# Seven block products for eight in the down projection of a feed-forward stage, with the rests of the activation blocks on VectorE

**Trace summary.** One profiled execution on the slowest core, in us unless ns is written; L12 is line 12 of the kernel. 1 busy time (PEld: TensorE's weight loads), 2 busy tenths in 40 slices (PEclk: granted clock), 3 DMA queues, 4 the chain that ended last, 5 costly groups with the idle time before them and its releaser, 6 DMA issues. The chain is left out here.

```text
span 1471.1 us, 25013 instructions; the slowest of 8 cores (1461.2 to 1471.1 us)
## 1 busy us (share of the span) xinstructions
PE 1402.9 (95%) x10120; PEld 1360.0 (92%) x10120; DVE 760.8 (52%) x1506; ACT 470.9 (32%) x834; POOL 452.4 (31%) x418
## 2 busy tenths in 40 slices
PE   3999999999999999999989999999999999999997
PEld 2999999999999999999979989998889988989997
DVE  6764454446354454545366677766576653231211
ACT  5523232232323232231346666521242225302001
POOL 1234443443424433442544222258440012000000
PEclk9999999999999999999988999999999999999999
DMA  6012121101111110101111132373966752389980
GB/s 202 21 29 58 35 73 38 58 29 58 55 32 58 54 62 29 58 29 58 44 60 44 58 102 88 102 211 115 273 182 174 222 149 82 130 258 330 333 281 16
DMA packets 95810, 157.86 MB, mean 107 GB/s; under 512 B 25424, under 2 KB 62672, under 8 KB 95696
## 3 DMA queue, kind: packets, MB, share of 16 engines
q1 hardware_dynamic: 95696, 156.25, 33.9%
HBM read 140.63 MB, written 15.59 MB: 106 GB/s over the span
## 5 line engine op out<-in xcount | busy, mean ns | idle before, releaser
L435 POOL TENSOR_TENSOR ffn_w_lo<-g_w_raw,ffn_w_hi 128x512 fp32r<-128x512 f32 x190 | 253.3, 1346 | 313.0 <-ACT ffn_w_hi L723 311.4
L625 PE MATMUL ffn_bank<-ffn_h,ffn_w_hi 128*128 128x396 f32 x624 | 214.6, 344 | 4.7 <-DVE ffn_h L873 2.7
L626 PE MATMUL ffn_bank<-ffn_h,ffn_w_hi 128*128 128x396 f32 x624 | 214.0, 343 | 0.0
L627 PE MATMUL ffn_bank<-ffn_h,ffn_w_lo 128*128 128x396 f32 x624 | 213.5, 342 | 0.0
L723 ACT ACTIVATE ffn_w_hi<-g_w_raw 128x512 fp32r<-128x512 f32 x190 | 115.2, 627 | 218.2 <-PE ffn_bank L202 79.8
L200 PE MATMUL ffn_bank<-ffn_mid_hi,ffn_w_hi 128*128 128x396 f32 (+1 forms) x528 | 171.8, 325 | 8.4 <-DVE ffn_mid_lo L948 5.5
L953 DVE SCALAR_TENSOR_TENSOR g_x<-ffn_bank,g_x 128x396 f32<-128x396 f32 (+1 forms) x264 | 134.3, 520 | 72.1 <-PE ffn_bank L202 63.7
L201 PE MATMUL ffn_bank<-ffn_mid_lo,ffn_w_hi 128*128 128x396 f32 (+1 forms) x528 | 170.6, 323 | 0.0
L202 PE MATMUL ffn_bank<-ffn_mid_hi,ffn_w_lo 128*128 128x396 f32 (+1 forms) x528 | 170.6, 323 | 0.0
L200 PE MATMUL prj_bank<-prj_h,prj_w_hi 128*128 128x396 f32 (+1 forms) x408 | 135.3, 332 | 2.6 <-DVE prj_pre L1496 1.4
L201 PE MATMUL prj_bank<-prj_h,prj_w_hi 128*128 128x396 f32 (+1 forms) x408 | 132.4, 324 | 0.0
(11 more groups left out here) (309 smaller groups left out, 2509.7 us busy)
## 6 DMA issues: line engine op xcount, KB each, us to landing
late_late_raw<-in_w_in SPq DMA_DIRECT2D x56, 512.0 KB, 4.6
g_w_raw<-in_ffn_w_gate SPq DMA_DIRECT2D x22, 512.0 KB, 4.2
g_w_raw<-in_ffn_w_down SPq DMA_DIRECT2D x22, 512.0 KB, 4.5
g_w_raw<-in_ffn_w_up SPq DMA_DIRECT2D x21, 512.0 KB, 4.5
g_w_raw<-in_w_in SPq DMA_DIRECT2D x17, 512.0 KB, 4.7
scratch_kv<-prj_out SPq DMA_DIRECT2D x16, 528.0 KB, 3.4
fin_w_ring<-in_ffn_w_gate SPq DMA_DIRECT2D x16, 512.0 KB, 19.1
fin_w_ring<-in_ffn_w_up SPq DMA_DIRECT2D x16, 512.0 KB, 18.8
```

Source lines behind the costliest of these rows:

```text
L435: pool.tensor_tensor(self.lo[:, k, :, :], self.source(i, g, pair, name), self.hi[:, k, :, :].bitcast(F32), ALU.subtract).then_inc(self.lo_ ...
L625: pe.matmul(sums, w_hi, hi, start=first and kc == 0, stop=False, skip_group_check=True)
L626: pe.matmul(sums, w_hi, lo, start=False, stop=False, skip_group_check=True)
L627: mm = pe.matmul(sums, w_lo, hi, start=False, stop=kc == KC // 2 - 1, skip_group_check=True)
```

**Starting point.**

- three timed runs: 1473.37, 1494.67, 1496.90 us; median 1494.67 us
- the profiled execution: 1472.98 us, its slowest core's span 1471.1 us
- cores of the profiled execution: 1461.2 to 1471.1 us, granted TensorE clock 0.99 to 1.00
- PE busy, whole span: 1402.9 us (95%)
- VectorE, ScalarE, GpSimd busy, whole span: 760.8 us (52%), 470.9 us (32%), 452.4 us (31%)
- first feed-forward stage: about the first 765 us

**Task.**

```python
def swiglu(x, w_gate, w_up, w_down):
    return (jax.nn.silu(x @ w_gate) * (x @ w_up)) @ w_down

def layer(x, sc_buf, gdn_buf, gdn_s, segments, w):
...
    x = x + 0.5 * swiglu(rmsnorm(x, n_f1), f1_g, f1_u, f1_d)
    h = rmsnorm(x, n_mix)
    proj = h @ w_in
...
    merged = jax.nn.sigmoid(gate_a) * (y_a @ w_a) + jax.nn.sigmoid(gate_b) * (y_b @ w_b)
    x = x + merged @ w_o
    x = x + 0.5 * swiglu(rmsnorm(x, n_f2), f2_g, f2_u, f2_d)
```

**Change tried.** In nine of the eleven pairs (all but the first and the last) the down products of the two wide parts are made as seven block products, with the halves of the 1024 output features as the other block dimension. Per pair that is 28 parts of three passes at 396 columns for 16 parts of six; the third part's eight parts of 256 columns stay and come first (`last_rows`), and all eight PSUM banks are used. The products of one row of banks are accumulated: P6, P7 and P4 go on top of P1 in the same four banks, and VectorE reads each running sum into x before the next product is added. VectorE also makes four sums of blocks of down weights, four sums of activation blocks (S1 to S4), and the rest of nine activation blocks for six; GpSimd splits 24 weight operands per pair for 20. In the gate and up products the order is altered: P2 gets a bank of its own, and ScalarE copies P1, P6 and P7 out of the accumulating bank where VectorE summed the last two before. The slot of each operand in the ring and what it waits for are now worked out by a program from the order of the last uses.

```diff
-PAIR_OPS = ("B11", "B21", "T2", "B12", "T3", "B22", "T1", "T4")
-PAIR_STEPS = ("P1", "Z1a", "P2", "Z1b", "P6", "Z2a", "P7", "Z2b", "P5", "P4", "P3")
-USED_UP = {"B11": "Z1a", "B21": "Z1b", "T2": "P6", "B12": "Z2a", "T3": "P7", "T1": "P5", "T4": "P4", "B22": "P3"}
+PAIR_OPS = ("B11", "B21", "B12", "T2", "B22", "T3", "T1", "T4")
+PAIR_STEPS = ("P1", "Z1a", "P2", "Z1b", "Z2a", "P6", "Z2b", "P7", "P5", "P4", "P3")
 PLAIN_STEPS = tuple(f"{third}{half}{f}" for f, order in ((1, ("Za", "Zb", "Ta", "Ua", "Tb", "Ub")), (2, ("Ua", "Ub", "Za", "Zb", "Ta", "Tb")))
                     for third, half in order)
 PLAIN_BLOCK = {"Za": "Z1", "Zb": "Z2", "Ta": "A11", "Tb": "A12", "Ua": "A21", "Ub": "A22"}
-PLAIN_BANK = {"T1": (0, 0), "U1": (1, 0), "T2": (2, 0), "U2": (1, 1)}
-PRODUCTS = {"P1": ("a", "A11", "B11"), "P2": ("a", "A12", "B21"), "P6": ("b", "S2", "T2"), "P7": ("b", "S3", "T3"),
-            "P4": ("b", "A22", "T4"), "P5": ("c", "S1", "T1"), "P3": ("c", "S4", "B22"),
-            "Z1a": ("z1", "Z1", "B11"), "Z1b": ("z1", "Z2", "B21"), "Z2a": ("z2", "Z1", "B12"), "Z2b": ("z2", "Z2", "B22")}
-OPENS = ("P1", "P6", "P5", "Z1a", "Z2a")
-DOWN_OPS = [("d", "00"), ("d", "10"), ("d", "01"), ("d", "11")]
+PLAIN_BANK = {"T1": 0, "U1": 1, "T2": 2, "U2": 1}
+PRODUCTS = {"P1": ("A11", "B11"), "P2": ("A12", "B21"), "P3": ("S4", "B22"), "P4": ("A22", "T4"), "P5": ("S1", "T1"),
+            "P6": ("S2", "T2"), "P7": ("S3", "T3"),
+            "Z1a": ("Z1", "B11"), "Z1b": ("Z2", "B21"), "Z2a": ("Z1", "B12"), "Z2b": ("Z2", "B22")}
+PAIR_BANK = {"P1": 0, "P6": 0, "P7": 0, "P4": 0, "P2": 1, "P5": 2, "P3": 2}
+OPENS = ("P1", "P2", "P5", "Z1a", "Z2a")
...
+PLAIN_DOWN_OPS = ("B11", "B21", "B12", "B22")
+SEVEN_DOWN_OPS = ("B11", "B21", "B12", "B22", "T2", "T1", "T3", "T4")
+HALF_C = KC // 2
 THIRD_ORDER = (2, 1, 0)
-DOWN_PARTS = [(0, 2), (0, 1), (1, 2), (1, 1), (0, 0), (1, 0)] + [(c, b) for c in range(2, KC) for b in THIRD_ORDER]
+FIRST_DOWN = [(c, 2) for c in range(HALF_C)] + [(c, b) for c in range(HALF_C) for b in (1, 0)] \
+    + [(c, b) for c in range(HALF_C, KC) for b in THIRD_ORDER]
+LAST_DOWN = [(c, b) for b in THIRD_ORDER for c in range(KC)]
+SEVEN_DOWN = [("Z", c) for c in range(KC)] + [(p, c) for p in ("P1", "P2", "P6", "P5", "P7", "P3", "P4") for c in range(HALF_C)]
+ROW_BANKS, OTHER_BANKS = (0, 1, 2, 4), (6, 7, 3, 5)
...
+        self.pool_lows = ()
+        if self.seven_down:
+            self.ops += [("d", n) for n in SEVEN_DOWN_OPS]
+            self.sums += [("d", n) for n in ("T1", "T2", "T4", "T3")]
+            self.down = SEVEN_DOWN
+            self.highs = ("11", "Z1", "Z2", "22", "S1", "S3", "S2", "12", "S4")
+            self.lows = ("Z1", "Z2", "22", "11", "S1", "S3", "S2", "12", "S4")
+            self.pool_lows = ()
+        else:
+            self.ops += [("d", n) for n in PLAIN_DOWN_OPS]
+            self.down = FIRST_DOWN if self.plain else LAST_DOWN
...
+    def down_bank(self, n, what, c):
+        if not self.seven_down:
+            return n % 6
+        if what == "Z":
+            return (ROW_BANKS if c < HALF_C else OTHER_BANKS)[c % HALF_C]
+        return (ROW_BANKS if PAIR_BANK[what] == 0 else OTHER_BANKS)[c]
...
+FIRST, STEADY, FINAL = GroupPlan("plain", "plain"), GroupPlan("seven", "seven"), GroupPlan("seven", "plain")
+PLANS = [FIRST] + [STEADY] * (GROUPS - 2) + [FINAL]
...
+        def wait_bank(eng, g, step):
+
+            k = PLANS[g].bank[step]
+            eng.wait_ge(free[k], READ_BASE[k][g] + PLANS[g].before[step] + 1)
...
+            def last_rows(g, c):
+                wait_bank(pe, g, ("d", "Z", c))
+                for f, op in enumerate(STEADY.down_ops("Z", c)):
+                    w_hi, w_lo = w.operand(g, "d", op)
+                    mm = three_passes(pe, out_of(g, ("d", "Z", c), width(2)), w_hi[:, c % HALF_C, :], w_lo[:, c % HALF_C, :],
+                                      high(f"Z{f + 1}"), low(f"Z{f + 1}"), f == 0, f == 1)
+                mm.then_inc(down_done, 1)
+
+            def down_products(g, p):
+                blk, op = PRODUCTS[p]
+                name = blk[1:] if blk[0] == "A" else blk
+                w.wait_lo(pe, g, "d", op)
+                wait_low(pe, g, name)
+                w_hi, w_lo = w.operand(g, "d", op)
+                for c in range(HALF_C):
+                    wait_bank(pe, g, ("d", p, c))
+                    out = out_of(g, ("d", p, c), WIDE)
+                    pe.matmul(out, w_hi[:, c, :], high(name), start=p in OPENS, stop=False, skip_group_check=True)
+                    pe.matmul(out, w_hi[:, c, :], low(name), start=False, stop=False, skip_group_check=True)
+                    pe.matmul(out, w_lo[:, c, :], high(name), start=False, stop=True, skip_group_check=True).then_inc(down_done, 1)
+
+            def seven_down(g):
+                for c in range(KC):
+                    if c % HALF_C == 0:
+                        w.wait_lo(pe, g, "d", "B21" if c == 0 else "B22")
+                        if c == 0:
+                            wait_low(pe, g, "Z2")
+                    last_rows(g, c)
+                for p in ("P1", "P2", "P6", "P5", "P7", "P3", "P4"):
+                    down_products(g, p)
...
+            def kept(g, pair, name):
+
+                stepped(act, g, (pair, name))
+                out = (mid if pair == "g" else sums)({"P1": "11", "P6": "12", "P7": "22"}[name])
+                act.copy(out, out_of(g, (pair, name), WIDE)).then_inc(read_sem(g, (pair, name)), 1)
...
+                kept(g, "u", "P6")
+                split_hi(g, "d", "B11")
+                mid_high(g, "Z2")
+                kept(g, "u", "P7")
+
+            def group(g):
+                gates(g)
+                split_hi(g, "d", "B21")
+                mid_high(g, "22")
+                split_hi(g, "d", "B12")
+                split_hi(g, "d", "B22")
+                mid_high(g, "S1")
+                mid_high(g, "S3")
+                mid_high(g, "S2")
+                split_hi(g, "d", "T2")
+                mid_high(g, "12")
+                mid_high(g, "S4")
+                for name in ("T1", "T3", "T4"):
+                    split_hi(g, "d", name)
...
+            def up_whole(g):
+                wait_read(dve, g, ("g", "P4"))
+                up_bank(g, "21", ("u", "P4"))
+
+            def up_sum(g, name):
+                base, step = {"11": ("P1", "P2"), "22": ("P7", "P5"), "12": ("P6", "P3")}[name]
+                wait_read(dve, g, ("u", base))
+                stepped(dve, g, ("u", step))
+                dve.tensor_tensor(sums(name), out_of(g, ("u", step), WIDE), sums(name), ALU.add).then_inc(read_sem(g, ("u", step)), 1)
+                wait_read(dve, g, ("u", step))
+                wait_silu(dve, g, name)
+                dve.tensor_tensor(mid(name), sums(name), mid(name), ALU.mult).then_inc(up_done, 1)
...
+            def combine_mid(g, name):
+                if name == "S1":
+                    wait_up(dve, g, "21")
+                    dve.tensor_tensor(mid("S1"), mid("21"), mid("22"), ALU.add).then_inc(combined, 1)
+                elif name == "S3":
+                    dve.tensor_tensor(mid("S3"), mid("11"), mid("21"), ALU.subtract).then_inc(combined, 1)
+                elif name == "S2":
+                    wait_combined(dve, g, "S1")
+                    dve.tensor_tensor(mid("S2"), mid("S1"), mid("11"), ALU.subtract).then_inc(combined, 1)
                 else:
-                    read(i, g, pair, "P3", buf, "12", "12", 1)
...
+                    wait_up(dve, g, "12")
+                    dve.tensor_tensor(mid("S4"), mid("12"), mid("S2"), ALU.subtract).then_inc(combined, 1)
+
+            def mid_low(g, name):
+                wait_high(dve, g, name)
+                dve.tensor_tensor(low(name), mid(name), high(name).bitcast(F32), ALU.subtract).then_inc(low_done, 1)
...
+            def add_product(g, p):
+
+                half, b, before = {"P1": (0, 0, None), "P2": (0, 0, "P1"), "P6": (1, 0, None), "P5": (1, 1, None), "P7": (1, 1, "P5"),
+                                   "P3": (1, 0, "P6"), "P4": (0, 1, None)}[p]
+                for c in range(HALF_C):
+                    if before is not None:
+                        wait_read(dve, g, ("d", before, c))
+                    add(g, (p, c), c + HALF_C * half, b).then_inc(read_sem(g, ("d", p, c)), 1)
...
+            def group(g):
+                gates(g)
+                mid_low(g, "Z1")
+                up_third(g, "Z2")
+                mid_low(g, "Z2")
+                up_sum(g, "22")
+                for t in ("T1", "T2", "T4"):
+                    w.combine(dve, g, "d", t)
+                up_whole(g)
+                combine_mid(g, "S1")
+                combine_mid(g, "S3")
+                combine_mid(g, "S2")
+                mid_low(g, "22")
+                mid_low(g, "11")
+                mid_low(g, "S1")
+                mid_low(g, "S3")
+                up_sum(g, "12")
+                combine_mid(g, "S4")
+                for name in ("S2", "12", "S4"):
```

(189 more changed lines are left out.)

607 lines of the change are left out of this document (293 added, 314 removed).

**Predicted.** TensorE was taken to bound the pairs, busy 62.83 of 64 us. Saving 2.16 us a pair less 1.5 to 2.3 us of waits left 0 to 6 us of the whole: 1469 us forecast from 1473, range 1453 to 1498 us.

**After the run.** Slower: a run takes 1.4% more time than it did.

The changed kernel takes 1490.4 us (the middle of the times counted) where the kernel before takes about 1470 us: ratio 1.0145, 95% interval 1.0127 to 1.0162. That is some 21 us slower. (In many executions of every kernel here the cores of one die run at a lower clock; times and ratios leave those out, and where a trace is of such an execution, a core with the higher clock is read.)

What follows compares the result with a forecast made beforehand.

Steps and rivals of the forecast that it cites:

- The saving: TensorE in the nine pairs: 12 wide passes fewer a pair, 2.16 us, so at most 19.4 us, giving 1454 us.
- The chain ahead of the first add: VectorE from the end of P5: sixteen activation steps at about 0.55 us and three weight sums, near 11 us.
- The wait: TensorE ahead of down product P1: some 1.2 us a pair, about 2 us if rests slow down beside GpSimd.
- the next pair's first bank: After the block products: VectorE's adds hardly catch up, so this bank comes about 0.3 us late.
- The clock: TensorE's passes: wide ones put 0.18 us apart; the forecast had no term for a lower clock.
- The gate and up part: Gate and up products of a pair: no gain or cost of their own; TensorE taken as busy 62.83 of 64 us.
- The slow side: Nine pairs: rests and sums wait for ScalarE's high parts, 5 us over; about 1503 us; slower by over 2%: 0.09.
- Total against place: VectorE in a pair: about 12 us more, 43 of some 63 us; the total fits, but its place matters.

**Why the prediction was wrong.**

The forecast was 1469 us, 4 us less than before, as a saving of 2.16 us a pair less 1.5 to 2.3 us of waiting. The kernel came out 1.45% slower (1.27 to 1.62%), some 21 us. Two terms of the sum failed: TensorE's wait for the first add was put at 1.2 to 2 us and measured 3.9 us, and the lower clock behind that wait was put at nothing and cost 1.8 us.

**The main cause.** From the end of up product P5 (one of the last three of a pair) VectorE has 13.2 us of sums and rests ahead of the first add that frees a bank for the down products, and TensorE has only about 10 us of work in that time. TensorE waits 3.9 us in each of the nine pairs, and behind the wait its granted clock falls from 2.4 to 1.2 GHz for some 3 us, which costs another 1.8 us. Together 5.7 us a pair against the 2.15 us saved: the seven down products lose 3.5 us a pair, 32 us in nine. With only VectorE's weight sums cut and its rests of the wide blocks left out, a pair fell from 68.07 to 63.27 us and the clock stayed up.

**The saving: right.** Twelve wide passes at 0.18 us are 2.16 us a pair. The traces have 396 passes for 408, and what is left of a pair without its waits and slow passes is 62.4 us against 64.56 us with the down products plain.

**The chain ahead of the first add: right in kind, too short.** I had put sixteen activation steps and three weight sums at 11 us; it took 13.2 us. The difference is mostly three operations that were stretched, in all nine pairs alike: 1.60, 0.96 and 1.64 us where such an operation otherwise takes 0.69, 0.57 and 0.56 us, 2.4 us in all. The first and the last started 0.2 to 0.3 us behind the start of an operation of GpSimd, and the middle one while one ran; each ended only after GpSimd's. I had allowed 0.8 us for this. By the Trainium skill, "SBUF — State Buffer", section "Who interferes with whom", a VectorE instruction with two inputs in SBUF contends with a GpSimd instruction that reads SBUF, and whichever issues first holds the other off. The trace agrees: the stretched ones are sums and rests with both inputs in SBUF, and the adds, which read one input from PSUM, kept 0.34 us (narrow) and about 0.5 us (wide) a piece beside GpSimd. No run took GpSimd's work out of this stretch, so its share of the wait, 2.4 of 3.9 us if every stretched operation delays the first add in full, is an estimate from these durations.

**The wait: 1.2 to 2 us forecast, 3.9 measured.** It came in two parts, since the last part of the third token part also needs a bank that the up sum of the last product had not yet been read from; I hadn't looked at that bank. It divides the wait and doesn't lengthen it: the first down product, P1, has to wait for the first add in any case. The 0.3 us more that I had put down for the next pair's first bank didn't show; TensorE waits nowhere else in these pairs.

**The clock: left out of the sum.** I took the passes behind the wait at 0.18 us; they start 0.33 us apart. With the idle time filled by repeated passes the same waits for VectorE cost no clock, and a pair took 66.26 us for 68.07, 16 us in nine pairs, though it made 30 passes more. The kernel took 1471 to 1473 us, 19 us less and level with the kernel before (ratio 1.0034, 0.9992 to 1.0076). So most of the net loss hangs on the clock. By the Trainium skill, "TensorE: Matmul & The Clock Gate", Part 1, the array's clock has an idle state of 1.2 GHz and a busy one of 2.4 GHz; the trace agrees: a pass lasts 0.53 us for 0.34 us where the granted clock is 0.50.

**The gate and up part: put at nothing, and it gained.** With it alone, and plain down products, the kernel took 1455 us, 1.1% less than before (0.8 to 1.3%). A pair took 64.56 us for 65.98; 1.0 us of that are the waits that the kernel before still had and that were gone, and for the other 0.4 us no cause was found, nor which part of the new order removed the waits. I had treated TensorE's 62.83 busy of 64 us as full and never priced those waits. This gain hides part of the loss: without it, if the two parts add up, the change would have cost 1.4 us a pair more.

**The slow side.** I had named waits of 5 us a pair through ScalarE's high parts, with 1503 us as the outcome. Waits and clock together came to 5.7 us. The way named was not it: with ScalarE's parts and their waits left in and VectorE's work reduced, 0.7 us of waits were left. That 5.7 us lies near the 5 us named there is luck.

**Total against place.** I argued that VectorE's total still fits (43 of some 63 us; it became 45.9 of 68) and that its place matters. But moving the work within the stretch didn't help: with the adds of the third part put ahead of five rests, the wait ahead of the first block product fell from 2.2 to 0.5 us, one of 3.1 us appeared ahead of the third, and a pair took 68.9 us. Two weight sums moved out of the stretch, into idle time of VectorE, took 0.8 us off the waits, and cutting all four sums of a pair to 8 of 512 columns took off no more: VectorE then waits 0.4 us for the next up product (P4), and two sums behind it run beside GpSimd and take 2.85 us for 1.1. Only with the rests left out as well did the first add come early enough, 9.9 us behind P5. What binds is the amount of VectorE's work between these last up products and the block products. Not tried: moving the rests to GpSimd, or other banks for the next pair.

**What to carry to other kernels.**

A scheme that saves passes of TensorE for sums and adds of VectorE has to be priced in the stretch where those sums stand, not over the loop: here VectorE was at 67% of a pair and still 3.9 us late. Price each wait of TensorE with the clock that follows it; here 3.9 us of waiting cost 5.7 us. And measure the parts of a change by themselves: one part here won 1.1% and the other lost over 2%.

**What the runs showed of the hardware.**

The fall of the clock isn't a fixed price. With the four weight sums of a pair cut to a sliver, all nine pairs of a core had the same waits (0.5 and 2.2 us, with 0.7 us of passes between them), yet in two pairs the granted clock stayed at 1.00 (period 65.6 us), in three it fell for a time (67.2 us), and in four for longer (68.3 us). Three of these windows, taken at the same place of a pair:

```profile
218.10:222.60 4.50, 4.36 (x24) 4.39 (x25) 4.50 (x13) 0.63 (x1) 2.00 (x2) 1.00 0.01 2
283.70:288.20 4.50, 4.33 (x16) 4.36 (x17) 4.32 (x13) 0.63 (x1) 1.01 (x2) 0.64 0.02 4
...
483.80:488.30 4.50, 4.33 (x13) 4.35 (x14) 3.94 (x12) 0.00 (x0) 0.82 (x1) 0.50 0.00 0
```

So waits of 0.5 and 2.2 us with 0.7 us of passes between them lowered the clock in seven pairs of nine, and shortening the waits from 3.9 to 3.1 us a pair didn't lower what the clock cost on the cores read (1.8 us, then 1.9 us with the sums cut and 2.2 us with two of them moved). Other cores differ though their waits don't: with two sums moved, the eight cores all waited 3.1 us a pair, and the mean period ran from 66.9 to 68.2 us.
